# Another dealing of two instruction streams: the scan's steps beside twelve of the eighteen steps of differential attention

### What is the reference?

```python
def _rwkv7_scan(r, w, k, v, kk, b):
    def step(state, inp):
        r_t, w_t, k_t, v_t, kk_t, b_t = inp
        sa = jnp.einsum('bhvk,bhk->bhv', state, -kk_t)
        state = (state * w_t[:, :, None, :] + sa[..., None] * b_t[:, :, None, :]
                 + v_t[..., None] * k_t[:, :, None, :])
        return state, jnp.einsum('bhvk,bhk->bhv', state, r_t)
    ...
# behind the scan: y = group norm of y per head, then (y * ln_g + ln_b + bonus) * g

def _diff_attention(q1, q2, k1, k2, v, lam):      # for each block i of 128 queries:
    ...
        p1 = jax.nn.softmax(jnp.where(mask, s1, NEG_INF), axis=-1)
        p2 = jax.nn.softmax(jnp.where(mask, s2, NEG_INF), axis=-1)
        return jnp.einsum('bhqk,bhkd->bhqd', (p1 - lam * p2).astype(v.dtype), v)
# behind it: o = rms_norm(o, sub_g) * (1 - lambda_init)

y = jnp.concatenate([ya, yb, yc, yd], axis=-1)
x = x + g1 * (y @ w_out[l])
```

### Which lines change?

The 27 steps of the recurrent mixer are dealt beside the first 12 of the 18 attention steps (units 1 to 12) instead of beside all 18; the last six attention steps (units 13 to 16, the taking of the last values, the closing norm) follow without any step of the other stream. Nothing else differs. The even deal gave 1 and 2 steps in turn behind the attention's steps; the new one gives 2, 2, 2, 3 three times over.

```diff
     plan += alternate(a["gating"] + a["prepare"], b["intra"])
     plan += alternate(a["forget"], b["prepare"] + b["intra"])
-    plan += alternate(a["diff"], b["scan"] + b["end"])
+    last = 6
+    plan += alternate(a["diff"] - last, b["scan"] + b["end"]) + [0] * last
     streams = [att, rw, modulation]
```

### What does the profiler show before the change?

The page is one execution under the profiler, slowest core; times in us unless marked ns, Lnnn a source line. Parts: engine busy times, 40 slices in busy tenths (PEclk is TensorE's granted clock), DMA queues, the critical chain, the costliest instruction groups (busy, mean ns, idle before and its releaser), DMA issues. The chain is left out here.

```text
span 2825.7 us, 32839 instructions
## 1 busy us (share of the span) xinstructions
PE 2404.7 (85%) x11740; PEld 1926.2 (68%) x11740; DVE 1598.8 (57%) x2304; ACT 1083.4 (38%) x1633; POOL 185.2 (7%) x201
## 2 busy tenths in 40 slices
PE   2998687799989799868779998978987887499994
PEld 1777575588868577757558886857776666387773
DVE  4554656355555455465635555542345653499996
ACT  2343234333341234323433334122223423377773
POOL 0001100000000000110000000000000001222222
PEclk9998899899999799889989999979997997699997
DMA  6550000122224255000012222422363000599995
GB/s 243 190 184 5 1 31 12 64 90 93 92 106 162 74 193 179 5 1 31 13 62 90 94 92 108 160 65 92 127 223 105 1 30 32 200 395 398 399 394 190
DMA packets 94922, 354.89 MB, mean 126 GB/s; under 512 B 12736, under 2 KB 14416, under 8 KB 92496
## 3 DMA queue, kind: packets, MB, share of 16 engines
q1 hardware_dynamic: 87344, 329.16, 32.7%
q0 software_dynamic: 4288, 14.69, 1.5%
q10 hardware_dynamic: 3168, 9.45, 0.8%
HBM read 339.60 MB, written 22.04 MB: 128 GB/s over the span
## 5 line engine op out<-in xcount | busy, mean ns | idle before, releaser
L475 PE MATMUL ps<-a_hi,w_hi 128*128 128x512 f32 x1408 | 568.0, 403 | 80.6 <-PEq L325 58.0
L477 PE MATMUL ps<-a_hi,w_lo 128*128 128x512 f32 x1408 | 563.4, 400 | 0.0
L436 DVE TENSOR_TENSOR w_lo<-ring,w_hi 128x1024 fp32r<-128x1024 f32 x184 | 225.1, 1225 | 493.8 <-ACT w_hi L431 493.8
L476 PE MATMUL ps<-h_lo,w_hi 128*128 128x512 f32 x1280 | 503.4, 393 | 0.0
L431 ACT ACTIVATE w_hi<-ring 128x1024 fp32r<-128x1024 f32 x184 | 194.5, 1058 | 589.1 <-PE ps L477 574.0
L475 PEld LDWEIGHTS ps<-a_hi,w_hi 128*128 128x128 f32 x1408 | 268.0, 190 | 148.2 <-issue 65.9
L477 PEld LDWEIGHTS ps<-a_hi,w_lo 128*128 128x128 f32 x1408 | 267.3, 190 | 65.6
L476 PEld LDWEIGHTS ps<-h_lo,w_hi 128*128 128x128 f32 x1280 | 243.1, 190 | 61.9 <-issue 2.9
L2747 DVE TENSOR_TENSOR moe_w_lo<-p,moe_w_hi 128x1024 fp32r<-128x1024 f32 x198 | 260.5, 1365 | 13.8 <-ACT moe_w_hi L2845 12.3
L2845 ACT ACTIVATE moe_w_hi<-p 128x1024 fp32r<-128x1024 f32 x216 | 228.6, 1062 | 69.0 <-PE ps L2788 68.6
L1883 PE MATMUL ps<-p_lo,half_hi 128*128 128x512 f32 x352 | 139.3, 396 | 0.0
(11 more groups left out here) (584 smaller groups left out, 4424.2 us busy)
## 6 DMA issues: line engine op xcount, KB each, us to landing
ring<-in_ffn_up SPq DMA_DIRECT2D x88, 512.0 KB, 3.4
p<-in_moe_gate SPq DMA_DIRECT2D x72, 512.0 KB, 6.4
p<-in_moe_up SPq DMA_DIRECT2D x72, 512.0 KB, 6.6
p<-in_moe_down SPq DMA_DIRECT2D x72, 512.0 KB, 7.7
vt<-in_ada SPq DMA_DIRECT2D x64, 512.0 KB, 3.8
ring<-in_w_in SPq DMA_DIRECT2D x48, 512.0 KB, 4.6
ring<-in_ffn_down SPq DMA_DIRECT2D x16, 1408.0 KB, 6.5
p<-in_ada SPq DMA_DIRECT2D x32, 512.0 KB, 5.1
```

Of the source, the lines that this page charges most:

```text
L436: self.c.nc.vector.tensor_tensor(self.c.w_lo[:, s % 2, :], self.c.slot(s), self.c.w_hi[:, s % 2, :].bitcast(F32), ALU.subtract).then_inc(s ...
L475: nc.tensor.matmul(bank, c.w_hi[:, s % 2, at], hi(kt), start=(kt == 0), stop=False)
L476: nc.tensor.matmul(bank, c.w_hi[:, s % 2, at], lo(kt), start=False, stop=False)
L477: ins = nc.tensor.matmul(bank, c.w_lo[:, s % 2, at], hi(kt), start=False, stop=(kt == KT - 1))
```

### How fast was the old version?

| | us |
|---|---|
| median of three runs | 2829.76 |
| profiled execution | 2827.6 |
| its span | 2825.7 |
| busy: TensorE / VectorE / ScalarE | 2404.7 / 1598.8 / 1083.4 |
| mean granted TensorE clock | 0.919 |
| last phase, first layer: first VectorE operation of the units to the last gating product | 397.26 to 482.6 |

### What was predicted before the run?

TensorE, nearly full in the mixers' last phase, was taken as the bound. Per layer 10 + 1 - 4.7 + 0.2 = 6.5 us, less about 1 us for the clock; two layers 11 us, so 2841 us, range 2827 to 2858 us.

### Did it help?

Run time went up by 0.93%.

The kernel takes 2855.91 us (median of four runs, 2855.47 to 2860.18) against 2830.89 us for the kernel before on the same chips: the ratio is 1.0093, with a 95% interval of 1.0077 to 1.0109. It is slower by some 25 us; 2841 us was forecast.

A forecast was written before the change was run, and what follows sets the result against it.

The forecast's parts named there:

- units 1 to 12 were put at 11 us longer: Beside the first twelve attention units, per layer: 10 us of TensorE for extra scan chunks plus 1 us of exposed waits.
- the four lone units were to give back 4.7 us: Units 13 to 16 without scan chunks: 17.2 us before, about 12.5 us after, returning 4.7 us a layer.
- the tail: After the last mix: some 10.8 of 17.8 us go, but the scan's closing chain adds about 11; 0.2 us longer.
- the 1 us to be gained at the output projection: Ahead of the output projection TensorE idles less and may keep its clock: about 1 us less a layer.
- TensorE as the bound there: In the mixers' last phase TensorE is nearly full: busy 16.55 of 17.30 us over one attention head at full clock.
- about 10 us of its work for the 2.7 extra chunks: Beside the first eleven steps, eight scan chunks instead of five and a third cost TensorE about 10 us more.
- The lone units' 12.5 us: Last four units alone: VectorE and the exponentials still need about 12.5 us, estimated from VectorE's 12.47 us busy.
- the waits laid bare: Scan steps following each other without an attention step between expose waits between TensorE, ScalarE and VectorE: 1 us net.
- the clock, counted as 1 us gained a layer: TensorE idles less ahead of the output projection and may keep its clock: about 1 us less a layer.
- the closing chain, put at 11 us: The scan's closing operations, mean to six VectorE operations, ahead of step 13 with nothing between: about 11 us.

### Why the prediction had the direction and under half of the size

The change deals the recurrent scan's 24 steps and its three closing steps beside the first twelve of the sixteen units of differential attention, and lets the last four units and the attention's closing run alone. I forecast 2841 us; 2855.91 was measured, against 2830.89 before. By stage and layer, in the two traces: units 1 to 12 were put at 11 us longer and grew by 14.6 and 15.5; the four lone units were to give back 4.7 us and gave 3; the tail, that is the scan's closing chain and the attention's closing, was put at 0.2 us longer and grew by 4.8 and 3.7; and the 1 us to be gained at the output projection did not come.

**The main cause.** Beside the first twelve units TensorE has little room, in units 5 to 12 almost none, and a chunk of the scan (three of its steps) put there costs about its TensorE time. In units 5 to 8 TensorE was busy 16.80 of 17.22 us before; with three chunks there instead of two the four units take 22.05 us, with TensorE busy 20.65; 3.6 of the 4.8 us are the third chunk's own, since two chunks in a like order take 18.46 us. At 3.6 us each, the 2.7 chunks added to units 1 to 12 come to 9.6 us a layer (an estimate), the largest part of their growth. When two of the three matmuls of each scan output were left out, units 1 to 12 became 4.0 and 5.6 us shorter in the two layers, 81% and 86% of the busy time taken from TensorE, and 75% in units 5 to 8 at full clock. With the scan dealt so densely but its closing steps left at the end, the kernel took 2847.79 us against 2828.38, 19.4 of the 25 us, new neighbours included. With the scan at its old density and only the closing steps put in one block behind unit 16 it took 2821.96 us against 2828.38, so the block by itself costs nothing there; ahead of the lone units, where the change has it, it goes with the other 5.6 us.

**What held.** TensorE as the bound there, and about 10 us of its work for the 2.7 extra chunks in each layer: the third chunk's 3.6 us in a head (four units) at full clock make 9.6 of it. The lone units' 12.5 us also held at full clock: with the closing steps left at the end, the units from mix 13 to mix 16 (VectorE's last operation of a unit) took 11.43 us at a granted 1.00, and in the change 1.1 us lead up to mix 13.

**First step that failed: the waits laid bare, put at 1 us a layer.** When the first two steps of a chunk follow each other, VectorE must wait while the right-hand side is copied by ScalarE, behind the next unit's exponential, and multiplied again by TensorE. With these neighbours at the old density the kernel took 2839.74 us against 2829.19: units 1 to 12 grew by 6.7 and 5.8 us. At full clock it is 1.2 us in units 5 to 8 (18.46 against 17.22 us) and 1.6 in units 9 to 12, 2.8 us together where 1 was forecast. The first four units grew by 3.8 and 2.9 us, but there one scan step more was dealt and the clock fell, so that isn't the neighbours' alone. The wait for `sa` alone came to 8.3 us in units 1 to 12 of the change; it does not stand among the waits of before.

**Second step that failed: the clock, counted as 1 us gained a layer.** I looked only at the idle time ahead of the output projection. It did shrink, from 9.56 to 6.84 us in the first layer, but the 13.4 us behind the phase got a granted 0.62 against 0.65 before, so nothing was gained. The lone part itself leaves TensorE idle, 8.55 us busy of 14.26 in the lone units, and its granted clock fell there to 0.74, and to 0.68 in the attention's closing. The float32 mean of the scan's closing chain, four records, took 3.53 us in the first layer's trace against 1.95 with TensorE kept busy. With matmuls added whose results nobody reads, the clock stayed near 1.00 and the closing took 6.96 us instead of 9.25. The lone units from mix 13 to mix 16 took 13.16 us at the lower clock and 11.43 at full clock. Together that is 4 us a layer lost instead of 1 gained (2.3 and 1.7). It is why the lone units returned 3 us and not 4.7, and 2.3 of the 3.7 to 4.8 us by which the tail, called a wash, became longer (13.35 or 12.28, and 9.25, against 17.85). The Trainium skill, page "TensorE: Matmul & The Clock Gate", part 1 ("The HAM clock gate"), says that the array's clock is set by how busy TensorE has lately been, with half rate when it is not; a granted 0.50 in the first 4 us of the attention's closing, behind lone units in which TensorE was busy 60% of the time, agrees.

**Third step, a smaller miss: the closing chain, put at 11 us.** Alone ahead of unit 13 it took 12.28 us at a granted 0.98 and 13.35 at 0.86; that is the rest of the tail's growth.

**What may not be the change's doing.** In units 1 to 4 the granted clock was 0.83 and 0.91 in the change and 1.00 before. With the scan at its old density and only the closing steps moved, these four units, dealt as before, took 16.99 us at 0.80 in one layer and 15.25 at 1.00 in the other. So some 1.7 of the first layer's 14.6 us (an estimate from that difference) may be chance in the traces.

What stays open: only in units 5 to 12 of the first layer, at full clock, do density (3.6 us a head) and neighbours (1.2 and 1.6) add up to the growth; elsewhere each fills or opens waits of the others and the clock moves as well. What the block of closing steps costs by itself ahead of the lone units was not run. And the profiled execution of the change lies 4 us above its other three, which have no trace; where those were faster isn't known.

### What carries over to other kernels?

Ahead of dealing one stream more densely beside another, take the busy share of the busiest engine in that very stretch: at 98% on TensorE (units 5 to 8) a step that moves in costs about its TensorE time, and what moves out gives back only down to the other engines' chain. A step that needs the result of the step before it, through another engine's queue, belongs behind a step of the other stream; a new order at the old density cost 10.5 us of the whole time here (with one scan step more in each layer's first head, and what the clock did), and 1.2 to 1.6 us in a head at full clock. A stretch that is left alone with TensorE half idle is to be priced at the clock it will get, not at that of the crowded stretch.

### What did the runs show of the hardware?

A chain with no filler between its links was not dearer than the woven one: the tail took 17.64 us with the granted clock at 0.81 and 15.29 us at 1.00, against 17.85 woven, because the other stream's closing could run behind it in the queues of TensorE and ScalarE while VectorE finished. The same tail of the same kernel differed by 2.35 us between two layers with the clock. Nor did the same instructions always meet the same clock: the first four units, dealt alike and behind the same work, ran at 1.00 in both layers of the trace before (15.27 us) and at 0.80 in the first layer of the trace with the closing steps in one block (16.99 us). A stage read from one trace holds such chance.

Holding the clock was not free: 13 added matmuls kept it at 0.96 to 1.00 through 34 us of each layer, yet of the three stages only the closing, where none was added, became much shorter (6.96 us against 9.25). And whole times of one kernel varied by more than such effects: the kernel before ran between 2820.85 and 2833.45 us in 13 runs, so these terms were read from stages.
